# Column quarters for two modulation blocks at the turn between layers, picks ahead of token rows, and a later first piece of hh

## What was changed

- The blocks m1.4 and m1.3 are multiplied in column quarters. m1.4's quarters are spread after the convolution's rows are turned. The shift m1.3 is added by VectorE straight from PSUM, without ScalarE's copy into M.
- In both layers `send_picks(0)` goes ahead of the token rows 0 to 3, and `queries(2)` goes ahead of both; `key_scores(1)` also comes before the token rows.
- SyncE waits with hh's first piece for the dot of item 47 (of 0 to 49) in place of that of item 45. All later pieces stand behind it in the same queue.

```diff
-QUARTERED = [n for n in STREAM if n in ("m0.2", "m0.4", "m0.3")]
+QUARTERED = [n for n in STREAM if n in ("m0.2", "m0.4", "m0.3", "m1.4", "m1.3")]
...
+HELD_BACK = LAST0 - 2
...
-                if n >= REFILL and BUFFER[n] == AREA:
+                if n == REFILL:
+                    sp.wait_ge(sem("dots_made"), HELD_BACK + 1)
+                elif n > REFILL and BUFFER[n] == AREA:
                     sp.wait_ge(sem("dots_made"), AREA_ITEM + 1)
...
-                    modulation("m1.4")
+                    modulation("m1.4", spreads=False)
                     pe.wait_ge(sem("conv_made"), 1)
                     turn_rows(YC, TURN_BANK).then_inc(sem("conv_turned"), 1)
+                    spread_quarters("m1.4")
...
-                    if g or l:
+                    if g == 0:
+                        pe.wait_ge(sem("sel_used"), PARTS * l + 1)
+                    else:
                         pe.wait_ge(sem("xb_copied"), GROUPS * l + g)
...
                 queries(1)
-                token_rows(0)
                 turn_queries(1)
-                token_rows(1)
                 key_scores(1)
-                token_rows(2)
-                token_rows(3)
-                pe.wait_ge(sem("xb_copied"), GROUPS * l + 4)
+                queries(2)
                 send_picks(0)
-                queries(2)
+                for g in range(4):
+                    token_rows(g)
                 turn_queries(2)
...
-                take_modulation(f"m{l}.{SHIFT2}")
+                copy_quarters(f"m{l}.{SHIFT2}")
...
                 if late:
-                    taken(dve, f"m{j // 2}.{shift}")
-                V.tensor_tensor(H[:, :], H[:, :], M[:, shift, :], ALU.add).then_inc(sem("h_made"), 1)
+                    bank = BLOCK_BANK[f"m{j // 2}.{shift}"]
+                    made(dve, f"m{j // 2}.{shift}")
+                    V.tensor_tensor(H[:, :], H[:, :], PS[:, bank, :], ALU.add).then_inc(sem("h_made"), 1)
...
```

More of the change, by code:

```diff
@@ L507, in wide_block, with modulation @@
                     ins.then_inc(ring_used, 1)
-            def modulation(name, between={}, pieces=(0, 1)):
+            def modulation(name, between={}, pieces=(0, 1), spreads=True):
                 l, s = int(name[1]), int(name[3])
@@ L513, in modulation @@
                 if name in QUARTERED:
-                    quarter_block(name, V_MB + 6 * l + s, between=between)
-                    spread_quarters(name)
+                    quarter_block(name, V_MB + 6 * l + s, between=between, pieces=pieces)
+                    if spreads:
+                        spread_quarters(name)
                 else:
@@ L945, in _ @@
                 queries(1)
-                token_rows(0)
                 turn_queries(1)
+                key_scores(1)
                 gates(0)
[L949 to L952, removed]
                 queries(2)
+                for g in range(4):
+                    token_rows(g)
                 turn_queries(2)
@@ L1032, in norm @@
                 if late:
-                    taken(dve, f"m{j // 2}.{shift}")
-                V.tensor_tensor(H[:, :], H[:, :], M[:, shift, :], ALU.add).then_inc(sem("h_made"), 1)
+                    bank = BLOCK_BANK[f"m{j // 2}.{shift}"]
+                    made(dve, f"m{j // 2}.{shift}")
+                    V.tensor_tensor(H[:, :], H[:, :], PS[:, bank, :], ALU.add).then_inc(sem("h_made"), 1)
+                    dve.wait_ge(sem("h_made"), j + 1)
+                    V.sem_inc(bank_free[bank], 1)
+                else:
+                    V.tensor_tensor(H[:, :], H[:, :], M[:, shift, :], ALU.add).then_inc(sem("h_made"), 1)
             def add_gated(bank, gate):
```

## What the kernel has to compute

```python
for l in range(DEPTH):
    mp = jnp.split(jax.nn.silu(c_ctx) @ mod_w[l] + mod_b[l], 6, axis=-1)
    ms = [m[:, None, :] for m in jnp.split(jax.nn.silu(c) @ mod_w[l] + mod_b[l], 6, axis=-1)]
    hs = modulate(rms_norm(xs, norm1_g[l]), ms[0], ms[1])        # the same for xp with mp
    ...                                                          # attention + pool (l = 0), convolution (l = 1)
    xs = xs + ms[2] * ys
    hs = modulate(rms_norm(xs, norm2_g[l]), ms[3], ms[4])
    xs = xs + ms[5] * peer(hs, peer_wq[l], peer_subkeys[l], peer_u[l], peer_v[l])

def conv_mixer(h, w_in, conv_w, w_out):
    gb, gc, hh = jnp.split(h @ w_in, 3, axis=-1)
    ...                                # y: three taps over u = gc * hh
    return (gb * y) @ w_out

def peer(h, wq, subkeys, U, V):        # blocks of 128 tokens
    q = (xb @ wq).reshape(PEER_BLOCK, PEER_HEADS, 2, PEER_DK)
    s = jnp.einsum("nhpk,pek->nhpe", q, subkeys)
    ...                                # the best 16 of 128 of each half, the best 16 of their sums: idx, g
    act = jax.nn.gelu(jnp.einsum("nhed,nd->nhe", U[idx], xb), approximate=False)
    return jnp.einsum("nhe,nhed->nd", g * act, V[idx])
```

## Where the time went without the edit

| what | value |
|---|---|
| time, median of 3 runs | 623.4 us (622.36 to 629.85) |
| the profiled execution's own time | 621.54 us |
| its span, slowest core; all cores | 619.7 us; 603.7 to 619.7 us |
| moved by DMA | 199.65 MB, mean 322 GB/s |
| TensorE, VectorE, ScalarE, GpSimd busy | 69%, 41%, 26%, 19% |
| chain that ended last | DMA 44%, PE 30%, DVE 9%, issue 8%, ACT 6% |
| hh's first piece issued | at 337.14 us |
| last dot of layer 0; first gather of layer 1 | at 359.79 us; at 453.26 us |

### Its profile

How to read it: one execution, slowest core, us unless ns; L and a number is a source line. 1 busy time by engine, 2 the same in 40 slices (tenths; PEclk the granted TensorE clock), 3 DMA queues, 4 the chain that set the end, 5 groups by cost and what they waited for, 6 DMA issues and landing times.

```text
span 619.7 us, 5161 instructions; the slowest of 8 cores (603.7 to 619.7 us)
## 1 busy us (share of the span) xinstructions
PE 425.6 (69%) x1769; PEld 140.8 (23%) x1769; DVE 252.4 (41%) x755; ACT 163.6 (26%) x435; POOL 118.6 (19%) x141
## 2 busy tenths in 40 slices
PE   3969869771774486482568659998857668766665
PEld 0427443430221121020001113323322202110001
DVE  1311622173734444552333130211556566664333
ACT  4103241142332312321322121001323342523222
POOL 1006000012321323131332000000033332433310
PEclk9889889996995777586555869987767857655555
DMA  8999999999999999999999999999559999999991
GB/s 236 344 340 344 344 340 343 343 344 330 346 340 336 348 327 343 337 339 341 337 342 328 348 342 337 350 344 342 180 172 323 346 327 339 338 342 341 344 337 62
DMA packets 21804, 199.65 MB, mean 322 GB/s; under 512 B 2442, under 2 KB 2666, under 8 KB 3474
## 3 DMA queue, kind: packets, MB, share of 16 engines
q0 software_dynamic: 14112, 102.77, 49.3%
q1 hardware_dynamic: 7344, 96.28, 44.9%
q10 hardware_dynamic: 322, 0.27, 0.2%
HBM read 199.00 MB, written 0.31 MB: 322 GB/s over the span
## 4 chain that ended last, share of the span: by engine, by line
DMA 44%; PE 30%; DVE 9%; issue 8%; ACT 6%; POOL 2%; SPq 1%; DVEq 0%; POOLq 0%; ACTq 0%
DMA GBUF<-peer_uv,IDX 33%; PE PS L503 13%; PE PS L795 6%; DMA GBUF<-peer_uv,NEAR_IDX 6%; DMA RINGB<-weights 5%; DVE GBUF L1269 3%; PE PS L713 2%; PE PS L479 2%; PE PS L604 2%; POOL GBUF L464 2%; PE PS L536 1%; ACT AREA_D L971 1%; ACT GEL L970 1%; ACT AREA_A L935 1%; PE PS L614 1%
## 5 line engine op out<-in xcount | busy, mean ns | idle before, releaser
L795 PE MATMUL PS<-GBUF,AREA_D 128*64 128x512 f32 x392 | 157.1, 907 | 139.5 <-ACT AREA_D L971 138.0
L464 POOL DMA_INDIRECT GBUF<-peer_uv,IDX x96 | 103.6, 1079 | 416.4 <-PE PS L795 213.1
L1269 DVE CUSTOM_DVE_ANT_0 GBUF<-GBUF,AREA_A 128x1024 f32<-128x1024 f32 x64 | 78.1, 1224 | 97.3 <-DMA GBUF<-peer_uv,IDX 97.2
L795 PEld LDWEIGHTS PS<-GBUF,AREA_D 128*64 128x64 f32 x392 | 27.2, 178 | 255.3 <-ACT AREA_D L971 239.8
L969 ACT ACTIVATE GEL<-DOT 128x1 f32<-128x1 f32 x98 | 19.8, 202 | 242.4 <-DVE DOT L1269 242.3
L503 PE MATMUL PS<-RINGB,CONDX 128*64 128x512 f32 x192 | 55.7, 731 | 3.4 <-DMA RINGB<-weights 3.4
L1269 DVE CUSTOM_DVE_ANT_0 GBUF<-GBUF,AREA_B 128x1024 f32<-128x1024 f32 x16 | 19.6, 1226 | 44.7 <-DMA GBUF<-peer_uv,IDX 44.5
L971 ACT ACTIVATE AREA_D<-BAND,GEL 128x64 f32<-128x64 f32 x96 | 33.4, 348 | 3.1
L1269 DVE CUSTOM_DVE_ANT_0 GBUF<-GBUF,AREA_C 128x1024 f32<-128x1024 f32 x16 | 19.6, 1226 | 31.5 <-DMA GBUF<-peer_uv,IDX 31.4
L970 ACT ACTIVATE GEL<-GEL,GATE 128x1 f32<-128x1 f32 x96 | 28.3, 294 | 3.1
L503 PEld LDWEIGHTS PS<-RINGB,CONDX 128*64 128x64 f32 x192 | 16.2, 171 | 44.9 <-issue 40.6
(11 more groups left out here) (221 smaller groups left out, 437.2 us busy)
## 6 DMA issues: line engine op xcount, KB each, us to landing
RINGB<-weights SPq DMA_DIRECT2D x27, 2048.0 KB, 22.6
GBUF<-weights SPq DMA_DIRECT2D x14, 2048.0 KB, 22.2
AREA_A<-weights SPq DMA_DIRECT2D x3, 2048.0 KB, 15.2
AREA_A<-x_all SPq DMA_DIRECT2D x3, 512.0 KB, 8.4
GBUF<-peer_uv,IDX POOLq DMA_INDIRECT x96, 14.8
RINGB<-w_kv SPq DMA_DIRECT2D x1, 1024.0 KB, 35.4
OPS<-operands SPq DMA_DIRECT2D x1, 704.0 KB, 47.5
TAB<-table SPq DMA_DIRECT2D x1, 392.5 KB, 33.5
```

Of the source, the lines that this page charges most:

```text
L464: pool.indirect_dma_start(out=GBUF[:, i % GATHERS, :], out_offset=None, in_=peer_uv, in_offset=bass.IndirectOffsetOnAxis(ap=rows, axis=0))\
L795: ins = T.matmul(half_rows(ACC_BANK, half), WM[:, i % GATHERS, :], GBUF[:, i % GATHERS, c0:c0 + HALF], start=at == 0, stop=i == mine[-1], ...
L1269: V.tensor_tensor_reduce(out=rows, in0=rows, in1=XB[g][:, 0, :], scale=1.0, scalar=0.0, op0=ALU.mult, op1=ALU.add, accum_out=DOT[:, i % GA ...
```

## A guess before measuring

The prediction took transfers, at about 344 GB/s, as the bound, with 14.3 us unused at the turn's end. Terms of 3.5 + 3 + 3 + 3 = 12.5 us, less about 1.5, left 11 us: 612.4 us, range 607 to 619.

## On the chip

Faster: a run takes 2.4% less time than it did.

The changed kernel took 609.57 us (median of 10 runs, 607.31 to 614.0), the kernel before 626.74 us beside it (619.47 to 630.29). The ratio is 0.9761, with a 95% interval of 0.9706 to 0.9815. In a second set of runs it was 0.9773 (0.9699 to 0.9847). The ratios, and the mean spans and ranges over timed runs further on, leave out the executions that fell in a slower state of the chip. In the profiled executions the slowest core went from 619.7 to 610.3 us and the mean of the eight cores' spans from 614.1 to 606.0 us. The slowest and the fastest core were 16.0 us apart and are now 8.6.

A forecast was written before the change was run, and what follows sets the result against it.

The forecast's parts named there:

- the pause at the turn's end: Between 425 and 458 us, transfer shares of 0.70, 0.64 and 0.22 leave 14.3 us unused; nearly all the gain lies there.
- The 11 us of gain forecast: Whole kernel: indices 12.5 us earlier, less about 1.5 us because the seventh gather may be asked for late.
- The strongest way to lose: Third query product waits for delayed weights, picks wait behind it, gather queue starves: 11 us lost, 4.4 us added, about 628 us.
- The hold, put at 3 us: Layer 0's end: with hh's first piece sent some 5 us later, the last two dots' gathers land about 3 us sooner.
- The next weights have ten or so microseconds of slack: Weight stream after the delayed hh piece: the same bytes move in another order, with ten or so microseconds to spare.
- The quarters, put at 6.5 us: TensorE's chain in the turn: column quarters save 3.5 us for m1.4 and 3 us for m1.3.
- The picks, put at 3 us: Layer 1's first selection: part 0's picks go ahead of the token rows, behind the third query product, gaining 3 us.
- as feared: ScalarE, between first gathers and first weights: token rows and part 2's scores may delay the seventh gather, about 1.5 us off.
- The sum: Layer 1's indices: 3.5 + 3 + 3 + 3 = 12.5 us earlier, from m1.4, m1.3, picks and hold.

## Afterwards

### Why the prediction was right in sum and wrong in its parts

**The main cause.** The time falls because the transfers no longer pause at the end of the turn. 199.65 MB are moved before and after. Between 400 and 470 us the cores left 8.6 us of transfer time unused in the mean and now leave 0.5; the mean span falls by 8.1 us, from 614.1 to 606.0. The slowest core had the largest gap (share 0.79, so 14.7 us; now 0.98) and gains more than the mean (619.7 to 610.3 us in the profiled executions). By medians the kernel goes from 626.74 to 609.57 us, ratio 0.9761 (0.9706 to 0.9815). The later first piece of hh (one of the convolution's three input products) closes the gap by itself: with that wait moved and nothing else changed the kernel took 612.35 us, its mean span was 606.9 us and its unused time 0.5 us. The quarters and the new order without it close most of the same gap, to 2.0 us unused.

The two figures of 8.1 us are from one execution of each kernel. In sets of timed runs the mean span of the kernel before was 613.4 and 617.1 us and that of the changed kernel 604.7 and 606.4, so the gap before differs from execution to execution.

**What bounds the kernel: right.** The prediction named the transfers as the bound, the pause at the turn's end as the only room (14.3 us on core 0) and TensorE's chain as what must be shortened to close it. The forecast, 612.4 us in a range of 607 to 619, holds the measured 609.57. The 11 us of gain forecast lie just below the 11.6 to 18.4 us that the interval of the ratio gives on 626.74 us. A gain of over 2% had a chance of 0.41 and less than that 0.55; the interval of 1.9% to 2.9% doesn't settle which it was. The strongest way to lose, a third query product that waits for its late weights, didn't happen: on all eight cores it started without a wait for weights.

**The hold, put at 3 us: too small by a factor of three to four.** The prediction let the last two gathers of layer 0 land about 3 us sooner, with hh sent some 5 us later. On core 0 hh was sent 6.4 us later (343.55 against 337.14), and the last dot came 10.2 us sooner (349.59 against 359.79), in the mean of the cores 12.9 us. The gathers and the weights are in two queues and share the transfer engines. The step missed how slowly the gathers get on once weights are queued beside them: in the kernel before, from 343 to 358 us on core 0, the weight queue moved 4.36 MB and the gather queue 0.74 MB. Queue tables of the kernel before (packets, MB, share of the 16 engines; q1 has the weights, q0 the gathers). Core 5, window 343 to 351 us:

```profile
q1 hardware_dynamic: 124, 1.77, 60.1%
q0 software_dynamic: 125, 0.95, 39.3%
```

Core 0, window 350 to 358 us:

```profile
q1 hardware_dynamic: 169, 2.46, 90.9%
q0 software_dynamic: 28, 0.20, 7.7%
```

The Trainium skill says on the page "DMA: Bandwidth & Descriptors", section "Queues, rings and completion order", that each DMA engine takes turns between the queues that have work for it, a whole packet at a time. The trace agrees while both queues have much to move: 124 packets against 125. A weight packet is the bigger one (14.3 KB against 7.6), so the gathers get about a third of the bytes. Then comes a tail: on core 0 the last dot waited for the remaining gather packets, 28 of them in 8 us beside 169 of weights. Engines that are done with their share of the gathers while others still take turns would give such a tail; the trace doesn't tell the engines apart, so that is not shown. Sent 6.4 us later, the weights cost the gathers far less: with the hold the last two dots wait 2.20 and 2.70 us in place of 6.79 and 8.38.

**"The next weights have ten or so microseconds of slack": wrong.** That slack is counted against TensorE's old times. All parts of the change move TensorE forward, and none moves the weights forward. From 385 to 440 us on core 0 the transfers run at a share of 0.99 to 1.01, and in the turn TensorE waited for weights 9.2 us on core 0 and 5.8 in the mean, where it had not waited at all. It started on m1.3's second piece at 420.35 us before, without a wait, and at 412.92 now, after a wait of 3.89 us: 7.4 us earlier, though the last dot came 10.2 earlier and m1.4 had become shorter.

**The quarters, put at 6.5 us: 3 to 5 us by themselves, next to nothing beside the hold.** With the quarters alone the turn was 5.2 us shorter (82.9 against 88.1) and 4.9 us of unused transfer time went away. Some of the 5.2 us may be the clock's: two cores of the kernel before, with a granted clock of 0.74 and 0.77 from 400 to 470 us, had turns of 93.5 and 94.4 us, and the other six 86.2 in the mean. With the hold in place the quarters mostly turn work into waiting: the changed kernel with both blocks multiplied wide again took 609.53 us, as long as the changed kernel (609.57 and, once more, 611.2).

**The picks, put at 3 us: right as a step, small in the time.** From the addition of the second shift to part 0's indices it was 27.3 us on core 0 (425.48 to 452.81) and is 24.1 (418.53 to 442.59). VectorE's wait for the selection fell from 5.76 to 1.29 us. The seventh gather did come later after the first, as feared: 16.8 us against 13.7 on core 0. Without the hold the new order shortened the turn by 2.8 us, from 82.9 with the quarters alone to 80.1. In the changed kernel the old order put back gave 610.89 us, which these runs can't tell from 609.57 and 611.2.

**The sum: right because two misses cancel.** Indices were to come 12.5 us earlier; they came 10.2 earlier on core 0, and the first gather 11.8 in the mean. In the mean of the cores the sum had 9.9 us too few for the hold and, as the turn grew by 1.2 us where 9.5 were to come off, 10.7 too many for the rest; in a second execution 10.1 too few and 8.4 too many. That the two cancel is luck. A sum of terms was the wrong form: the parts draw on one budget. The turn of the changed kernel is no shorter than before (89.3 and 87.0 us in two executions, against 88.1), though the blocks in it are shorter: TensorE waits for the stream of weights, which fills it. The lower granted clock, 0.72 against 0.86 in the mean from 400 to 470 us, may have a part in that; no run parts the two. Without the hold, the other parts made the turn 80.1 us. Take the hold away and the kernel takes 615.15 us (mean span 607.7): still 6.4 of the 8.1 us, with 2.0 us unused. Each way closes most of the same gap, and once it is closed, 0.5 us is left there to win.

What the quarters and the new order bring beside the hold is small. In one set of runs the kernel with the hold alone took 612.35 us (mean span over the runs 606.5), with the new order and the shift from PSUM added 609.53 (604.9), and with the quarters added and the old order kept 610.89 (605.6). That is 1.6 us of mean span for the order and the shift, and 0.9, at the edge of the scatter, for the quarters. All three parts together, in other sets, took 609.57 and 611.2 us (604.7 and 606.4), level with two of them. The ratios alone would give the hold only half of the gain (0.9877 against 0.9761 and 0.9773), but they rest on the kernel before, which was at 620.97 us in the one set and at 626.74 and 625.12 in the others.

The unequal gaps before (shares of 0.79 to 0.95) go mostly with the time of the first gather: the core with the earliest, at 441.2 us, has 0.95, and the two with the long turns at a low granted clock, at 453.3 and 452.6 us, have 0.79 and 0.80. One core doesn't fit: its first gather came latest, at 455.2 us, after the latest last dot, at 368.2 us, and its share is 0.87. Why the clock fell on those two is open.

### What to carry to other kernels

Where the bytes are fixed and the transfers bound, count the idle transfer time first: it is the budget of every change, and savings on the compute chain are not added up beyond it, nor beyond the point where that chain catches up with its own stream. Then look at who waits for the last small transfers of a stage: bulk data queued in front of a stage's end can wait until that end's own loads are all but in. Here that left the transfers at full share, freed the chain behind, and cost 2.7 us of new waits for weights in the mean, which was less than it won. Slack read from a trace holds only for the old times of the consumer; move the consumer by as much as the sum says and read the slack again.

### What the hardware showed that was not expected

- Two queues with work shared the transfer engines by packets, not by bytes: from 343 to 351 us 115 to 133 weight packets against 118 to 125 gather packets on five of the eight cores, 1.77 MB against 0.95 on one of them. A few late packets can then hold a consumer for long: VectorE waited 8.38 us for the last gather on core 0, whose 1 MB would take some 3 us at the 341 GB/s moved there (an estimate).
- A wait for weights may cost more than itself. On core 0 TensorE had run at a granted clock of 1.00 from 360 to 385 us, 24.02 of 25 us busy, and then waited 2.50 and 2.33 us for c_out's pieces; the first half took 3.65 us and the second 5.72, and the granted clock was 0.68 from 405 to 425 us, between the levels of 1.2 and 2.4 GHz. In the mean of the cores that stretch had 0.95 to 1.00 in the three kernels without such waits, 0.97 with 2.7 us of them, 0.94 with 4.3, and 0.75 to 0.87 with 5.8 to 6.5. That the waits are the cause isn't shown, as two cores of the kernel before fell to 0.81 without one. From 400 to 470 us the mean granted clock went from 0.86 to 0.72 and the time fell all the same; with the old order put back it was 0.86 with a mean span of 605.1 us against 606.0. So in the changed kernel this clock hardly reached the time.
